# Reciprocals of gates and softmax sums: from ln and exp on ScalarE to VectorE's reciprocal

### Which function is being tuned?

```python
def fox_core(q, k, v, Fq, Fk, qpos, kpos):          # forgetting attention
    s = einsum('bqhd,bkhd->bhqk', q, k) * ATTN_SCALE
    s = s + (Fq[..., :, None] - Fk[..., None, :])   # (heads moved ahead)
    s = where(kpos <= qpos, s, -inf)
    p = softmax(s, axis=-1)
    return einsum('bhqk,bkhd->bqhd', p, v)

# layer 0
fq, fk, fv, fz, logf_p, sq, sk, sv, sz = ab_project(rmsnorm(hp, norm0_g), w_in0, b_forget)
fo = fox_prompt(fq, fk, fv, logf_p)
so = sb_prompt(sq, sk, sv)
mix = concatenate([fo * silu(fz), so * silu(sz)], axis=-1)   # silu(z) = z / (1 + exp(-z))
hp = hp + einsum('bsn,nd->bsd', mix, w_out0)
# the same for 32 running streams of 16 new rows over 1024 cached ones; then layer 1 (gMLP)
```

### What does the change do?

ScalarE keeps only the first exponential of a gate; VectorE adds 1, takes the reciprocal and multiplies, three dependent instructions in a row. The softmax sums go from two ScalarE instructions (ln, then exp of the negative) to one VectorE reciprocal straight from PSUM, and ScalarE's function for them goes away. Semaphore counts follow.

```diff
@@ dve_tile, kind "G"
-                dve.wait_ge(s_gs, 3 * GATE_NO[T] + 3)
+                k = GATE_NO[T]
+                dve.wait_ge(s_gs, k + 1)
+                dve.tensor_scalar(out=gtmp[:, 0:c1 - c0], in0=gtmp[:, 0:c1 - c0], scalar1=1.0, scalar2=None, op0=ALU.add
+                                  ).then_inc(s_gd, 1)
+                dve.wait_ge(s_gd, 2 * k + 1)
+                dve.reciprocal(out=gtmp[:, 0:c1 - c0], in_=gtmp[:, 0:c1 - c0]).then_inc(s_gd, 1)
+                dve.wait_ge(s_gd, 2 * k + 2)
                 dve.tensor_tensor(out=mixT[:, hg + hh, c0:c1], in0=bk[:, 0:c1 - c0], in1=gtmp[:, 0:c1 - c0], op=ALU.mult
                                   ).then_inc(s_ed, 1)
@@ act_tile, kind "G"
                 act.activation(out=gtmp[:, 0:n], in_=bk[:, 0:n], func=AF.Exp, scale=-1.0).then_inc(s_gs, 1)
-                act.wait_ge(s_gs, k + 1)
-                act.activation(out=gtmp[:, 0:n], in_=gtmp[:, 0:n], func=AF.Ln, bias=1.0).then_inc(s_gs, 1)
-                act.wait_ge(s_gs, k + 2)
-                act.activation(out=gtmp[:, 0:n], in_=gtmp[:, 0:n], func=AF.Exp, scale=-1.0).then_inc(s_gs, 1)
@@ act_values_fox is removed
-                act.activation(out=rowf, in_=banks[T % 3][:, 64:96], func=AF.Ln).then_inc(f_rs, 1)
-                act.wait_ge(f_rs, 2 * j + 1)
-                act.activation(out=rowf, in_=rowf, func=AF.Exp, scale=-1.0).then_inc(f_rs, 1)
...
-                act.activation(out=recip, in_=banks[6][:, :], func=AF.Ln).then_inc(f_r, 1)
-                act.wait_ge(f_r, 2 * k + 1)
-                act.activation(out=recip, in_=recip, func=AF.Exp, scale=-1.0).then_inc(f_r, 1)
@@ dve_values_fox, a stream
-                dve.wait_ge(f_rs, 2 * j + 2)
                 if j:
                     dve.wait_ge(f_gs, j)
+                dve.reciprocal(out=rowf, in_=banks[T % 3][:, 64:96]).then_inc(f_rs, 1)
+                dve.wait_ge(f_rs, j + 1)
                 dve.tensor_tensor(out=rowg, in0=banks[T % 3][:, 0:32], in1=rowf, op=ALU.mult).then_inc(s_ed, 1)
@@ dve_values_fox, a half
-                dve.wait_ge(f_r, 2 * k + 2)
+                dve.wait_ge(f_v, PROMPT_NO[g, s] + 1)
...
+                dve.reciprocal(out=recip, in_=banks[6][:, :]).then_inc(f_r, 1)
+                dve.wait_ge(f_r, k + 1)
                 dve.tensor_tensor(out=quot, in0=banks[7][:, :], in1=recip, op=ALU.mult).then_inc(f_o, 1)
```

More of the change, by code:

```diff
@@ L602, in build_program @@
         s_ea = sem("tile_kept_act")
-        s_gs = sem("gate_act_steps")
+        s_gs = sem("gate_exp_made")
+        s_gd = sem("gate_dve_steps")
         s_stg = [sem(f"stg{i}_stored") for i in range(3)]
@@ L619, in build_program @@
         f_v = sem("fox_values_added")
-        f_r = sem("fox_sums_act_steps")
+        f_r = sem("fox_sums_inverted")
         f_o = sem("fox_out_divided")
         f_g = sem("fox_out_gated")
-        f_rs = sem("fox_stream_sums_act_steps")
+        f_rs = sem("fox_stream_sums_inverted")
         f_gs = sem("fox_stream_out_gated")
@@ L733, in act_tile @@
                 n = QCH[i][1] - QCH[i][0]
-                k = 3 * GATE_NO[T]
+                k = GATE_NO[T]
                 act.wait_ge(s_pt, T + 1)
@@ L1146, in dve_values_fox @@
                 k = fox_half(g, hh, base)
-                dve.wait_ge(f_r, 2 * k + 2)
+                dve.wait_ge(f_v, PROMPT_NO[g, s] + 1)
                 if k:
                     dve.wait_ge(f_g, k)
+                else:
+                    dve.wait_ge(s_S, SUM_TOTAL)
+                dve.reciprocal(out=recip, in_=banks[6][:, :]).then_inc(f_r, 1)
+                dve.wait_ge(f_r, k + 1)
                 dve.tensor_tensor(out=quot, in0=banks[7][:, :], in1=recip, op=ALU.mult).then_inc(f_o, 1)
@@ L1190, in act_window @@
                     act_weights_sb(act, g, x)
-                elif not sb:
-                    act_values_fox(act, g, x)
         def dve_window(dve, g):
```

### Where does the old version spend its time?

How to read it: one execution, slowest core, us unless ns; L and a number is a source line. 1 busy time by engine, 2 the same in 40 slices (tenths; PEclk the granted TensorE clock), 3 DMA queues, 4 the chain that set the end, 5 groups by cost and what they waited for, 6 DMA issues and landing times.

```text
span 2543.9 us, 50276 instructions; the slowest of 8 cores (2520.1 to 2543.9 us)
## 1 busy us (share of the span) xinstructions
PE 2309.2 (91%) x17662; PEld 1490.3 (59%) x17866; DVE 662.0 (26%) x1296; ACT 818.4 (32%) x2207; POOL 538.3 (21%) x607
## 2 busy tenths in 40 slices
PE   3698989899899898989975999999999999999997
PEld 2556656467465575656643458888554454555665
DVE  2641111111121343434452430002332222211114
ACT  2415455555454434333352124444000000001111
POOL 2013322332223111110011002114433333310000
PEclk9999999999999999999987999999999999999998
DMA  9644455536545465555279535555676778639353
GB/s 198 202 53 60 69 71 72 61 55 82 64 72 60 60 84 73 73 64 84 41 101 171 170 123 70 64 65 59 95 92 71 83 82 99 72 54 190 50 83 141
DMA packets 306875, 224.71 MB, mean 88 GB/s; under 512 B 22864, under 2 KB 296656, under 8 KB 300880
## 3 DMA queue, kind: packets, MB, share of 16 engines
q0 software_dynamic: 264720, 142.67, 47.5%
q1 hardware_dynamic: 41344, 77.71, 9.8%
q10 hardware_dynamic: 576, 1.11, 0.2%
HBM read 327.35 MB, written 36.73 MB: 143 GB/s over the span
## 4 chain that ended last, share of the span: by engine, by line
PE 79%; DMA 8%; ACT 5%; issue 4%; DVE 2%; POOL 1%; SPq 0%; DVEq 0%; ACTq 0%; another core or an unknown queue 0%; POOLq 0%
PE bank L1570 18%; PE bank L670 13%; PE bank L676 13%; PE bank L1506 10%; PE bank L1784 8%; PE bank L1292 5%; DMA arena<-w_out 3%; DMA arena<-w_in 2%; DMA arena<-cfv 1%; PE bank L873 1%; PE bank L947 1%; ACT arena L967 1%; PE bank L1104 1%; PE bank L952 1%; PE bank L954 1%
## 5 line engine op out<-in xcount | busy, mean ns | idle before, releaser
L1570 PE MATMUL bank<-arena 128*128 128x512 bf16 (+1 forms) x3008 | 468.5, 316 | 6.9 <-issue 5.2
L676 PE MATMUL bank<-arena 128*128 128x256 bf16 (+2 forms) x3328 | 408.0, 279 | 34.9 <-DVE arena L525 18.0
L676 PEld LDWEIGHTS bank<-arena 128*128 128x128 bf16 (+1 forms) x3328 | 328.9, 101 | 99.8 <-issue 45.4
L670 PE MATMUL bank<-arena 128*128 128x512 bf16 (+1 forms) x2001 | 370.0, 338 | 12.3 <-ACT arena L747 4.6
L1570 PEld LDWEIGHTS bank<-arena 128*128 128x128 bf16 x3072 | 232.0, 98 | 243.2 <-issue 0.2
L382 POOL DMA_DIRECT2D arena<-w_in x188 | 141.1, 771 | 697.4 <-PE bank L1506 312.9
L670 PEld LDWEIGHTS bank<-arena 128*128 128x128 bf16 x2048 | 166.3, 99 | 190.0 <-issue 28.0
L1784 PE MATMUL bank<-arena 128*128 128x384 bf16 (+3 forms) x1728 | 253.2, 310 | 4.6 <-DMA arena<-w_out 4.6
L1506 PE MATMUL bank<-arena 128*128 128x256 bf16 (+1 forms) x2304 | 255.4, 273 | 1.6 <-DVE arena L1337 1.5
L1506 PEld LDWEIGHTS bank<-arena 128*128 128x128 bf16 (+1 forms) x2304 | 226.1, 99 | 30.6 <-issue 7.3
L1784 PEld LDWEIGHTS bank<-arena 128*128 128x128 bf16 (+1 forms) x1728 | 158.7, 99 | 99.0 <-issue 9.5
(11 more groups left out here) (181 smaller groups left out, 2350.2 us busy)
## 6 DMA issues: line engine op xcount, KB each, us to landing
arena<-w_in POOLq DMA_DIRECT2D x320, 256.0 KB, 11.1
arena<-xall SPq DMA_DIRECT2D x24, 1024.0 KB, 7.8
arena<-w_out POOLq DMA_DIRECT2D x20, 768.0 KB, 17.5
arena<-csk POOLq DMA_DIRECT2D x16, 512.0 KB, 8.1
arena<-csv POOLq DMA_DIRECT2D x16, 512.0 KB, 11.3
arena<-cfk POOLq DMA_DIRECT2D x16, 512.0 KB, 7.8
arena<-cfv POOLq DMA_DIRECT2D x16, 512.0 KB, 14.8
arena<-w_out POOLq DMA_DIRECT2D x8, 1024.0 KB, 21.9
```

The lines of the kernel that those rows point to most:

```text
L670: ins = pe.matmul(out=bk[:, 0:c1 - c0], lhsT=w[:, c, hh * 128:(hh + 1) * 128], rhs=hT[:, c, c0:c1], start=(c == 0), stop=(c == 15))
L676: ins = pe.matmul(out=bk[0:rows, 0:264 if n == 1 else 256], lhsT=hT[:, c, i * 128:i * 128 + rows], rhs=w[:, c, :], start=(c == 0), stop=(c ...
L1570: ins = pe.matmul(out=o, lhsT=slab[:, k, wc], rhs=h1T[:, k, t0:t1], start=(k == 0), stop=(k == 15))
```

### How long did it take before?

| | before |
|---|---|
| time, median of 3 runs | 2539.89 us (2538.11 to 2846.9) |
| profiled execution: time / span of its slowest core | 2545.48 us / 2543.9 us |
| busy PE / DVE / ACT / POOL | 91% / 26% / 32% / 21% of the span |
| chain that ended last: PE / DMA / ACT / issue / DVE | 79% / 8% / 5% / 4% / 2% |
| windows 0 to 7 (layer 0 attention) | about 180 to 1400 us |
| busy in 180 to 1000 us: PE / DVE / ACT | 746.83 / 175.80 / 403.74 us |

### What was predicted before the run?

The prediction took TensorE, 91% busy, to bound the kernel. To 2540 us it added 35 us, a fifth of 173 us of longer chains, less about 5 us for the lighter ScalarE: 2570 us, between 2530 and 2620 us.

### Faster or slower?

The kernel now needs 2.9% more time.

The changed kernel takes 2611.78 us (median of 4 runs, 2609.82 to 2614.74). Over the kernel before it stands at a ratio of 1.0288, 95% interval 1.0263 to 1.0312: slower by 2.9%, some 73 us (2611.78 against the middle of 2538.11 and 2539.89).

A forecast was written before the change was run, and what follows sets the result against it.

The forecast's parts named there:

- TensorE bounds the kernel, and its waits are short: Where the change acts, TensorE is 91% busy; largest waits 21.2 us for ScalarE's weights, 7.7 us for VectorE's quotient.
- The reciprocal takes several passes, 4.4 us at eight: On VectorE, a 512-column reciprocal at an assumed eight passes of 1.04 ns per column takes about 4.4 us.
- 173 us in all: Total growth of the chains: 32 large gates by 3.8 us each and 16 halves by 3.2 us each.
- A fifth is exposed: Of the 173 us of chain growth 35 us shows in the time; most hides behind VectorE's idle time.
- The three tiles of distance: A gate's bank is needed only three tiles later, given as a reason that most of the 173 us hides.
- The subtractions queue behind each reciprocal, and the single gate buffer makes ScalarE wait: Two ways the 35 us shows: forgetting windows' subtractions queue; ScalarE's exponential of the 64-column gate waits for the buffer.
- The forecast's strongest rival: Subtractions and buffer wait expose half of 173 us: about 2620 us, slower by 3%; slower by over 2% had chance 0.30.
- About 5 us for the lighter ScalarE; hardly any of the 59.7 us on the path: ScalarE loses two instructions per large gate and half, 59.7 us, hardly any on the path; gain about 5 us.
- The forecast's rival of a one-pass reciprocal: Reciprocal at 0.69 us: gate's chain unchanged within 0.2 us, half's 0.5 us shorter, about 2535 us; no chance of its own.

### Why was the prediction right on the side and too small by more than half?

The forecast was 2570 us, 30 us slower, with a chance of 0.30 for slower by over 2%. Measured were 2611.78 us, slower by 2.9% (about 73 us).

**The main cause.** A VectorE reciprocal of 128 x 512 fp32 takes 3.35 us where a one-pass operation takes 0.45 (SBUF) to 0.68 us (PSUM). With every reciprocal replaced by a multiplication by 1.0 of the same operands, and nothing else touched, the kernel took 2499.98 us: the length of the reciprocals costs 112 us, and moving the work off ScalarE by itself gains 37 us against the 2536.76 us of the kernel before beside it. The difference of the two is 75 us, what the changed kernel is above those 2536.76 us. Most of the cost falls in one place, the gate stretches of the forgetting windows (a gate stretch is the last part of a window, from the last query tile's scaling to the last gate product; it has four large gates, two small ones and two halves).

**"TensorE bounds the kernel, and its waits are short": right before the change, and no guide to after it.** The three gate stretches of the forgetting windows took 30 us each, with TensorE busy for 23.5 us and VectorE for 10.8. The change put 23 us more VectorE work into each, and they became 48 us long, with 34 us of VectorE work. 56 us of the growth lie there, 10 in the opening window's gate stretch, 10 in the rest of the same forgetting windows, and about nothing in the gate stretches of the stick-breaking windows (medians of the cores).

**"The reciprocal takes several passes, 4.4 us at eight": right in kind, too dear in size.** It took 3.35 us, 6.25 ns per column, six times the subtraction's 1.04. The forecast had each large gate's chain grow by 3.8 us and each half's by 3.2, 173 us in all. With the measured reciprocal and the 0.43 us of the addition (forecast 0.69) they grow by 32 x (0.43 + 3.35 - 1.26) + 16 x (3.35 - 1.21) = 115 us. Taken alone, this made the forecast too high and not too low: a fifth of 115 us is 23. The Trainium skill, "VectorE: DVE Perf Modes", walkthrough of the 8-slice pipeline, says that the reciprocal is an iterative divide with a repeat count of 8. The traces agree that it takes many times one pass, and disagree with a reading of that count as eight column times: 6.25 ns per column against 1.04.

**"A fifth is exposed": this step failed.** Of the chains' growth the forecast counted a fifth, 35 us, because VectorE is idle for most of the attention and a gate's bank is needed only three tiles later. It took VectorE's idle time over the whole attention for slack. The reciprocals' extra busy time over one pass is 32 x 2.90 + 16 x 2.67 + 16 x 0.31 + 16 x 0.17 = 143 us, and 112 us of it, 78%, came out in the time. In the forgetting windows' gate stretches the reciprocals add 17.7 us of VectorE work over the one-pass kernel, and the stretch grows by 19.5 to 20.3. These six gates and two halves per window come close together, in 30 us, and VectorE also makes what ScalarE's softmax exponentials read there. The three tiles of distance didn't cover a reciprocal either: TensorE's waits for a gate tile's bank came to 22.5 us. Giving these windows' 18 gates back to ScalarE brought 40 us (2571.50 us); giving back the 16 halves' sums brought 28 us (2584.01 us).

**"The subtractions queue behind each reciprocal, and the single gate buffer makes ScalarE wait": seen, but neither sets the time by itself.** With the large gates put behind the next step's subtractions the time was the same, 2611.25 us; TensorE waited 15 us less for the quotient and 20 us more for the bank of a gate tile. With a second gate buffer in the forgetting windows it was 2613.74 us (1.0268 of before, against 1.0288), and their gate stretches were shorter by only 1 to 3 us. The single buffer does set the pace in the opening window, by its timeline: six gates with no attention step between them, 30.9 us in place of 21.0. In the forgetting windows' gate stretches VectorE isn't busy without a break (34 of 48 us): a tile passes from TensorE over ScalarE to VectorE and back as a free bank, the reciprocals stand in that loop, and each engine waits in turn. What wasn't tried is to free the gate tile's bank earlier, so how the loss divides between VectorE's work itself and the three tile banks that wait for it stays open. The forecast's strongest rival, half of the 173 us exposed by the subtractions and the buffer wait, gave 2620 us and so came near the measured time, but by luck: its growth was too large, its two reasons, taken away one at a time, gained nothing or little, and its 5 us for ScalarE were 37.

**"About 5 us for the lighter ScalarE; hardly any of the 59.7 us on the path": failed too, the other way.** The forecast took 59.7 us of instructions off ScalarE and counted 5 us of gain; with one-pass operations on VectorE the gain was 37 us. In the stick-breaking windows ScalarE makes weights that TensorE waits for, and a gate's ln and exp stood in the same queue. Without them the four gate stretches there were 28 us shorter than before. In the first of them TensorE's waits for ScalarE and for the gate's product fell from 7.6 to 3.4 us, and its matmuls took 1.65 us less at a granted clock of 1.00 in place of 0.95. Whether the lighter queue or the gate's own shorter chain did it wasn't separated. The forecast's rival of a one-pass reciprocal, 2535 us against the 2499.98 measured, missed by the same term. With the true reciprocals the gain was spent on their length, and the sum came out near zero, which hid both terms in the measured result.

**A loop that the sum lacked.** With TensorE's waits the granted clock fell: it was 0.98 to 1.00 before and 0.76 to 0.79 after in the forgetting windows' gate stretches (core 0), and 0.98 to 0.99 in the one-pass kernel, where these stretches were back at 28 us. The same 199 matmuls were busy for 23.5 us before and for about 28 after, 4 to 5 us more per stretch. In the kernel with the gates behind the subtractions, 15 recorded matmuls right after a wait of 4.6 us took 5.95 us, where 16 took 3.62 us before it. How much of this is in the time wasn't separated: in the stretches of windows 5 and 6 that kernel had a granted clock of 0.83 against 0.76 and they were as long.

### What carries over to other kernels?

Price an unknown operation per column before its work is moved, then add it up stretch by stretch: 33% busy over the whole span was 70% in the 48 us where the gates and halves met. A change that takes work off one engine and puts longer work on another has two terms that can both be large; replace the long operation by a one-pass one of the same shape and they come apart in one run. When a reordering only moves TensorE's waits from one line to another, as here, look past the order: at the work in the stretch, the banks held for it, and the loop that passes through the engines in turn.

### What did the runs show of the hardware?

- RECIPROCAL fp32 on VectorE: 3.353 us for 512 columns from SBUF and 3.348 us from PSUM, 0.553 us for 64, 0.357 us for 32 (from PSUM): 6.25 ns per column, and at 512 columns PSUM or SBUF makes no difference.
- An fp32 addition of a constant (TENSOR_SCALAR) from SBUF to SBUF took 0.427 us for 512 columns and 0.215 us for 64, 0.47 ns per column, and a multiplication 0.454 and 0.241 us; from PSUM the multiplication took 0.681 us for 512 columns and 0.192 us for 32, 1.02 ns per column. That is why the added addition cost less than forecast. The Trainium skill, "VectorE: DVE Perf Modes", section on mode 2×_2P, says that an op with one tensor source, both sides in SBUF, makes two results per cycle, and that PSUM doesn't allow it; the rows agree, with half the time per column from SBUF.
- ScalarE's pair of ln and exp for the same 512 columns takes 1.21 to 1.26 us, well under half of VectorE's one reciprocal.
